# Hybrid gated encoder layer: branch gates computed after the memory attention as seven-product block pairs, u projection ahead of the attention

**Profiler page.** How to read it: one execution, slowest core, us unless ns; L and a number is a source line. 1 busy time by engine, 2 the same in 40 slices (tenths; PEclk the granted TensorE clock), 3 DMA queues, 4 the chain that set the end, 5 groups by cost and what they waited for, 6 DMA issues and landing times.

```text
span 2632.6 us, 35591 instructions; the slowest of 8 cores (2620.9 to 2632.6 us)
## 1 busy us (share of the span) xinstructions
PE 2589.2 (98%) x12477; PEld 1210.8 (46%) x12477; DVE 1044.8 (40%) x1820; ACT 709.2 (27%) x1331; POOL 275.0 (10%) x445
## 2 busy tenths in 40 slices
PE   7999999999999999999999999999999999999998
PEld 3444555444444444443444445544444444444443
DVE  6340574041754444443450008703065444444424
ACT  3221443243322121221121116523412112122113
POOL 1000132000000010101000002210000110010100
PEclk8999999999999999999999999999999999999999
DMA  9844979536645555555987644543453555555584
GB/s 199 179 75 78 154 133 181 87 73 106 163 69 83 86 80 82 84 86 84 267 187 168 141 76 97 105 88 66 74 91 61 81 84 82 87 81 84 85 201 163
DMA packets 87355, 292.95 MB, mean 111 GB/s; under 512 B 9744, under 2 KB 10128, under 8 KB 85392
## 3 DMA queue, kind: packets, MB, share of 16 engines
q0 software_dynamic: 60048, 201.75, 47.4%
q1 hardware_dynamic: 27136, 88.94, 11.1%
HBM read 472.45 MB, written 19.92 MB: 187 GB/s over the span
## 4 chain that ended last, share of the span: by engine, by line
PE 94%; DMA 3%; DVE 1%; issue 1%; ACT 0%; SPq 0%; POOL 0%; DVEq 0%; ACTq 0%; POOLq 0%
PE ps L600 69%; PE ps L838 21%; DMA RG<-wall 1%; PE ps L758 1%; PE ps L740 1%; DMA OT<-xs 1%; DMA HX<-xr 1%; PE ps L748 1%; PE ps L787 1%; PE ps L778 1%; PE ps L810 0%; DVE AR L1405 0%; DVE hT L1140 0%; DVE AR L1373 0%; POOL RG L1539 0%
## 5 line engine op out<-in xcount | busy, mean ns | idle before, releaser
L600 PE MATMUL ps<-hT,RG 128*128 128x512 bf16 (+1 forms) x4416 | 997.6, 379 | 3.4 <-ACT hT L903 2.5
L600 PEld LDWEIGHTS ps<-hT,RG 128*128 128x128 bf16 x4416 | 430.0, 98 | 488.7 <-issue 8.8
L600 PE MATMUL ps<-OT,RG 128*128 128x512 bf16 x2048 | 497.7, 382 | 14.0 <-DMA RG<-wall 14.0
L1539 POOL DMA_DIRECT2D RG<-wall x408 | 217.4, 536 | 2145.5 <-PE ps L600 1642.1
L838 PE MATMUL ps<-hT,RG 128*128 128x512 bf16 x1472 | 347.7, 379 | 0.0
L600 PEld LDWEIGHTS ps<-OT,RG 128*128 128x128 bf16 x2048 | 201.5, 98 | 260.3 <-issue 22.1
L838 PE MATMUL ps<-PER,RG 128*128 128x512 bf16 x1104 | 260.8, 379 | 0.5 <-DVE RG L1184 0.5
L600 PE MATMUL ps<-RG,hT 128*128 128x512 bf16 x1008 | 225.8, 381 | 0.0
L838 PEld LDWEIGHTS ps<-hT,RG 128*128 128x128 bf16 x1472 | 144.0, 98 | 173.7
L1275 DVE SCALAR_TENSOR_TENSOR AR<-OT 128x384 bf16<-128x384 f32 (+2 forms) x152 | 81.4, 578 | 241.7 <-ACT OT L1002 240.7
L600 PE MATMUL ps<-RG,AR 128*128 128x512 bf16 x800 | 173.2, 379 | 0.0
(11 more groups left out here) (187 smaller groups left out, 1714.1 us busy)
## 6 DMA issues: line engine op xcount, KB each, us to landing
RG<-wall POOLq DMA_DIRECT2D x312, 512.0 KB, 6.4
RG<-wall POOLq DMA_DIRECT2D x64, 384.0 KB, 5.0
GN<-row SPq DMA_DIRECT2D x32, 512.0 KB, 5.6
OT<-xr SPq DMA_DIRECT2D x16, 1024.0 KB, 20.9
y<-OT SPq DMA_DIRECT2D x30, 512.0 KB, 4.4
OT<-xs SPq DMA_DIRECT2D x8, 1024.0 KB, 11.8
HX<-xr SPq DMA_DIRECT2D x16, 512.0 KB, 5.7
RG<-wall POOLq DMA_DIRECT2D x32, 256.0 KB, 4.0
```

The lines of the kernel that those rows point to most:

```text
L600: ins = pe.matmul(psb(b, n), lhsT=lhsT, rhs=rhs, start=(i == 0), stop=(i == total - 1))
L1539: pool.dma_start(out=chunk(n)[:, 0:w], in_=wall[row * 128:(row + 1) * 128, 0:w]).then_inc(landed[SLOT_OF[n]], 16)
```

**Timings so far.**

| | value |
|---|---|
| time, median of 3 | 2633.52 us (2630.55 to 2637.81) |
| profiled execution: its own time, its span | 2634.39 us, 2632.6 us |
| spans of the 8 cores | 2620.9 to 2632.6 us |
| granted TensorE clock of the cores, share of full | 0.992 to 0.995 |
| PE busy | 2589.2 us, 98% of the span, 12,477 matmuls |
| DVE busy | 1044.8 us, 40% |
| ACT busy | 709.2 us, 27% |
| POOL busy | 275.0 us, 10% |
| chain that ended last | PE 94%, DMA 3%, DVE 1%, issue 1% |
| HBM read, written | 472.45 MB, 19.92 MB |

**Task.**

```python
h = rmsnorm(x, norm_gain)                               # x (4, 4096, 2048)
q_a, k_a, v_a, z_a, u_b, v_b, z_b, q_c, z_c, gates = split(h @ w_in)   # widths 1536, 512, 512, 1536,
                                                        # 1536, 1536, 1536, 1024, 1024, 3 * 2048
o_a = windowed_gqa_sink(q_a, k_a, v_a, sink) * silu(z_a)
o_b = gelu(u_b) * (w_s @ layernorm(gelu(v_b)) + b_s) * silu(z_b)      # w_s mixes 128-token chunks
o_c = memory_cross_attention(q_c, rmsnorm(mem), w_kv_mem) * silu(z_c)
g_a, g_b, g_c = split(sigmoid(gates))
merged = (o_a @ w_br_a) * g_a + (o_b @ w_br_b) * g_b + (o_c @ w_br_c) * g_c
return rmsnorm(x + merged @ w_out, final_gain)
```

**Modification.** All 32 z chunks are computed after the memory attention, as pairs 0 to 15 of the same block scheme that the merge gates use; merge gate pairs become 16 to 39, all of them by blocks, and only pair 0 is plain. The branch outputs are written without their z gate, and a new step `zp` multiplies them by it in place on VectorE. The u projection (Gelu) takes the place of z in front of the attention. The GpSimd products `rbz` and the VectorE products with z in `cpvm` are gone. The sums S1 and S2 are made in the v_b stage, S4 after the layernorm. The statistics of the second tile lie among pairs 1 to 8 and use one buffer. The spatial products are spread over pairs 2 to 13, and their four VectorE operations become one.

```diff
+Z_ORDER = [*range(12), *range(24, 32), *range(12, 24)]
+def pair_chunks(u):
+    if u >= 16:
+        return [("g", 2 * ((u - 16) // 3) + a, (u - 16) % 3) for a in range(2)]
+    return [("za", ch) if ch < 12 else ("zb", ch - 12) if ch < 24 else ("zc", ch - 24) for ch in Z_ORDER[2 * u:2 * u + 2]]
...
-    for ch in range(24):
+    for g in range(12):
         for s in range(2):
-            yield ("z", ch, s)
+            yield ("ub", g, s)
...
-        if i == 14:
-            for ch in range(24, 32):
-                for s in range(2):
-                    yield ("z", ch, s)
...
-    for g in range(12):
-        yield from weave([("ub", g, s, p) for s in range(2) for p in range(4)],
-                         [("sp", g - 2, s) for s in range(2)] if g >= 2 else [])
-        if tt == 0 and 1 <= g <= 8:
-            yield ("nstat", 2 * g - 2)
-            yield ("nstat", 2 * g - 1)
+    for i, (a, s) in enumerate(((0, 1), (1, 1), (0, 0), (1, 0))):
+        for p in range(4):
+            yield ("c", a, s, p)
+        if i:
+            yield ("zp", 0) + ((0, 1), (1, 1), (0, 0))[i - 1]
+    yield ("w", 1, 1)
+    yield ("gn", 0)
+    yield ("w", 1, 2)
+    yield ("zp", 0, 1, 0)
+    yield ("gn", 1)
+    yield ("w", 1, 5)
+    for u in range(1, 17):
+        yield ("w", u, 6)
+        if u > 1:
+            yield ("zp", u - 1, 0, 1)
+        if u < 16:
+            yield ("zp", u, 0, 0)
+        if 2 <= u <= 13:
+            yield ("sp", u - 2, 0)
+        yield ("w", u, 3)
+        yield ("w", u + 1, 1)
+        if u < 16:
+            yield ("zp", u, 1, 0)
+        if 2 <= u <= 13:
+            yield ("sp", u - 2, 1)
+        yield ("w", u, 7)
+        yield ("w", u + 1, 2)
+        if u < 16:
+            yield ("zp", u, 1, 1)
+        yield ("w", u + 1, 5)
+        yield ("w", u, 4)
+        if tt == 0 and 1 <= u <= 8:
+            yield ("nstat", 2 * u - 2)
+            yield ("nstat", 2 * u - 1)
...
@@ pe_program @@
+                        b = use(u % 2 if i in (1, 6, 7, 4) else 2 + u % 2 if i in (5, 3) else 4, nm)
+                        if i in (5, 6):
+                            pe.wait_ge(t_set, 4 * (39 * tt + u - 1) + (1 if i == 5 else 4))
...
@@ act_program @@
+                        act.activation(out=gate, in_=gate,
+                                       func=AF.Silu if u < 16 else AF.Sigmoid).then_inc(gate_set, 1)
...
                     elif kind == "nstat":
                         i = step[1]
-                        stg = view("HX", (i % 2) * 4096, 1024, F32)
-                        act.wait_ge(st_in[i % 2], 16 * (i // 2 + 1))
+                        stg = view("AR", 28672, 1024, F32)
+                        act.wait_ge(st_in, 16 * (i + 1))
                         act.activation(out=stg, in_=stg, func=AF.Square, accum_out=smc("st", i)).then_inc(st_sq, 1)
...
@@ dve_program @@
-                        dve.tensor_tensor(out=r2_of(dc), in0=rb_of(c)[:, s * 512:(s + 1) * 512], in1=oc,
-                                          op=ALU.mult).then_inc(dve_own, 1)
...
-                        for q in range(4):
-                            dve.scalar_tensor_tensor(
-                                out=t1[:, q * 128:(q + 1) * 128], in0=psb(b, 128, q * 128), scalar=smc("lng", g),
-                                in1=CC[:, g, :], op0=ALU.mult,
-                                op1=ALU.add).then_inc(*((evict[b], 1) if q == 3 else (cc_set, 1)))
+                        dve.scalar_tensor_tensor(
+                            out=t1.rearrange("p (q t) -> p q t", t=128),
+                            in0=psb(b, 512).rearrange("p (q t) -> p q t", t=128), scalar=smc("lng", g),
+                            in1=CC[:, g:g + 1, :].broadcast_to([128, 4, 128]), op0=ALU.mult,
+                            op1=ALU.add).then_inc(evict[b], 1)
...
+                    elif kind == "zp":
...
+                        dve.tensor_tensor(out=ot, in0=ot, in1=gate, op=ALU.mult).then_inc(z_mul, 1)
...
+                        if u < 39 and i in (6, 3, 7):
                             if i == 6:
-                                dve.wait_ge(*FULL[("w", tt, m, 5)])
-                            weight_sum(tt, m + 1, {6: 1, 3: 3, 7: 2, 4: 4}[i])
+                                dve.wait_ge(*FULL[("w", tt, u, 5)])
+                            weight_sum(tt, u + 1, {6: 1, 3: 3, 7: 2}[i])
+                        if 17 <= u < 39 and i == 4:
+                            weight_sum(tt, u + 1, 4)
+                        if 2 <= u <= 17 and i == 5:
+                            weight_sum(tt, u, 4)
...
@@ pool_program @@
-                        pool.tensor_tensor(out=rb_of(h), in0=rb_of(h), in1=OT[:, h * 1024:(h + 1) * 1024],
-                                           op=ALU.mult).then_inc(rbz_set, 1)
...
@@ sp_program @@
-                        elif i >= 2:
-                            sp.wait_ge(st_sq, i - 1)
-                        sp.dma_start(out=view("HX", half * 4096, 1024, F32),
+                        else:
+                            sp.wait_ge(st_sq, i)
+                        sp.dma_start(out=view("AR", 28672, 1024, F32),
                                      in_=xr_d[1024 + blk * 128:1024 + (blk + 1) * 128,
-                                              half * 1024:(half + 1) * 1024]).then_inc(st_in[half], 16)
+                                              half * 1024:(half + 1) * 1024]).then_inc(st_in, 16)
```

More of the change, by code:

```diff
@@ L93, in slot_side @@
     q = len(sc) // 4
-    return (sc[:2 * q] + den + pv[0] + pv[1] + sc[2 * q:3 * q] + pv[2] + sc[3 * q:] + last + pv[3])
+    return sc[:2 * q] + den + pv[0] + sc[2 * q:3 * q] + pv[1] + sc[3 * q:] + last + pv[2]
 OUT_ORDER = [[(c, tb) for c in range(4) for tb in range(8)],
@@ L167, in steps @@
                 yield ("v", lb, p)
[L168 removed]
+    for g in range(12):
         for s in range(2):
[L170 to L172 removed]
+            yield ("ub", g, s)
+        if tt == 0 and g in (4, 6, 8, 10):
+            yield ({4: "normh", 6: "normm", 8: "rstdhm", 10: "cc"}[g],)
     if tt == 0:
@@ L189, in steps @@
     yield ("ln",)
-    for g in range(12):
-        yield from weave([("ub", g, s, p) for s in range(2) for p in range(4)],
-                         [("sp", g - 2, s) for s in range(2)] if g >= 2 else [])
-        if tt == 0 and 1 <= g <= 8:
-            yield ("nstat", 2 * g - 2)
-            yield ("nstat", 2 * g - 1)
+    for i, (a, s) in enumerate(((0, 1), (1, 1), (0, 0), (1, 0))):
[32 more added lines that the diff above has]
+            yield ("nstat", 2 * u - 1)
     if tt == 0:
         yield ("nspread",)
[L199 to L205, removed]
+    for u in range(17, 40):
+        side = iter(branch_parts(u - 17))
+        for e in FIRST_ORDER if u == 17 else WINO_ORDER[len(branch_parts(u - 17))]:
+            yield next(side) if e == "b" else ("w", u, int(e))
     if tt == 0:
@@ L237, in chunks_of @@
         return [("vb", step[1], step[3])]
-    if kind == "g":
-        return [("g", step[2], 0)]
+    if kind == "c":
+        return pair_chunks(0)[step[1]:step[1] + 1]
     if kind == "w":
-        m = step[1]
-        return [("g", 2 * (m // 3) + a, m % 3) for a in range(2)]
+        return pair_chunks(step[1])
     if kind == "b":
@@ L260 @@
 PARTS_OF = [[0], [1], [2], [3], ["4a", "4b"], ["5a", "5b"], [6], [7], ["4a"], ["4b", "5a"]]
-SLOT_ORDER = ((0, 1, 6, 7, 2, 3, 4, 5), (2, 3, 6, 7, 0, 1, 4, 5))
+SLOT_ORDER = (2, 3, 6, 7, 0, 1, 4, 5)
 SLOT_OF, TURN_OF, BEFORE = {}, {}, {}
+PAIR_OF = {nm: (u, a) for u in range(40) for a, nm in enumerate(pair_chunks(u))}
 def place_chunks():
@@ L299, in place_gates @@
         for step in steps(tt):
+            if step == ("w", 17, 1):
+                free.append(4)
             if step[0] == "w" and step[2] in GATE_FROM:
                 buf[(tt, step[1]) + GATE_FROM[step[2]]] = free.pop(0)
+            if step[0] == "zp":
+                free.append(buf[(tt,) + step[1:]])
             if step[0] == "b" and step[4] == NK[step[1] % 3] // 4 - 1:
-                free.append(buf[(tt, step[1], step[2], step[3])])
+                free.append(buf[(tt, step[1] + 16, step[2], step[3])])
     return buf
@@ L311 @@
 GATE_BUF = place_gates()
+GATES = [(tt,) + step[1:] for tt in range(2) for step in steps(tt) if step[0] == "w" and step[2] in (2, 3, 7)]
+GATE_AT = {(tt, u) + WINO_GATE[i]: n + 1 for n, (tt, u, i) in enumerate(GATES)}
+Z_AT = {e: n + 1 for n, e in enumerate([(tt,) + step[1:] for tt in range(2) for step in steps(tt) if step[0] == "zp"])}
 def build_program():
@@ L392, in build_program @@
         s_own, t_set, gate_set = sem("s_own"), sem("t_set"), sem("gate_set")
-        st_in = [sem("st_in%d" % i) for i in range(2)]
+        st_in = sem("st_in")
         st_sq, st_sum, st_root, dg_set = sem("st_sq"), sem("st_sum"), sem("st_root"), sem("dg_set")
@@ L452, in build_program @@
         CC = PER[:, 9728:12800].bitcast(F32).rearrange("p (g t) -> p g t", t=128)
```

(156 more changed lines are left out.)

119 lines of the change are left out of this document (49 added, 70 removed), and 6 rows, old and new, of the table STORE0.

**Predicted.** TensorE was taken to bound the kernel wherever the change acts. Saved matmuls of -55 us plus statistics waits of 32 gave -23; with 2 or 3 us won at the first spatial product, 2608 us, range 2588 to 2625.

**After the run.** The changed kernel took 2606.55 and 2609.03 us, against 2634.3 us for the kernel before (median of 4), a ratio of 0.99 with a 95% interval of 0.9875 to 0.9925: 26.5 us faster. The profiled execution took 2606.55 us with a span of 2605.0 us.

A forecast was written before the change was run, and what follows sets the result against it.

The forecast's parts named there:

- 256 matmuls at 0.2145 us, 55 us, all on the path: Both tiles: the change takes 16 products of eight matmuls out of each tile, saving 55 us of TensorE time.
- Fourteen VectorE operations of about 0.69 us, 9.7 us, fit into a pair of 12.4 us without a wait: Tightly packed pairs: VectorE's 9.7 us of work per pair fits, with no wait of TensorE for it.
- The second load of each pair holds up product 7, about 4 us a time, 32 us in all: First tile's statistics pairs: one buffer delays ScalarE's copy of product 6, so TensorE waits eight times, costing 32 us.
- 2 or 3 us won at the first spatial product: At the first spatial product: a further gain of 2 or 3 us.
- The way to the other side, one more us per pair by handoffs: 32 new pairs, both tiles: handoffs between three engines cost another us each, 32 us in all, giving 2643 us.

The follow-up runs named there:

- run 16: Not a run label: in "on other cores of that run 16 matmuls", "that run" is the changed kernel's and 16 counts matmuls.

**Why the prediction was right, and where its split was off.**

The prediction was 2608 us; 2606.55 and 2609.03 were measured, against 2634.3 before. The outcome is the difference of two things. The change takes 256 matmuls of 128x512 away from a TensorE that was busy for 98% of the span, worth 56 us. Some 32 us of that was given back because the statistics of the second tile were moved into the tight new stage with one buffer in place of two. The load of every second square held up ScalarE, and with it TensorE, eight times; the granted clock of TensorE fell to half behind most of these waits. That the total came out within a microsecond is in part luck: the waits were smaller than forecast, and slow matmuls that the forecast did not have made up for it.

- **256 matmuls at 0.2145 us, 55 us, all on the path.** Right. With 256 matmuls put back into the changed kernel, its statistics loaded one per pair, the time rose from 2576.1 to 2632.3 us, by 56.2 us, to within 0.1% of the kernel before.
- **Fourteen VectorE operations of about 0.69 us, 9.7 us, fit into a pair of 12.4 us without a wait.** Right. A pair lasts 12.53 us and holds up to fifteen of them. With the statistics loaded one per pair TensorE was busy for all of the 135 us from 520 to 655, with VectorE at 78%.
- **The second load of each pair holds up product 7, about 4 us a time, 32 us in all.** Right as a mechanism and in the total, but not in its parts. Product 7 accumulates in the bank that holds product 6, so it waits until ScalarE has copied product 6 out, and ScalarE comes to that only after both squares. The forecast had 3.9 us of ScalarE's work and 5.1 us of load against 5.4 us in which TensorE is busy elsewhere, so a wait 1.5 us shorter than the load, 3.6 us, and 0.4 us for VectorE catching up. On the slowest core the load kept ScalarE for 3.9 to 5.9 us, 4.9 on average, the wait was 2.12 us shorter than that each time, and no wait for VectorE followed. Over all eight, the waits are only 22.3 us, 2.8 each, and not 32. The term that the forecast lacked is 11.0 us of matmuls at half the granted clock behind six of the waits; on average of the eight cores the two are 21.6 and 9.9 us. They add up in full: ScalarE's work before the copy and TensorE's matmuls before the next wait both start from the end of product 4, and the slow matmuls (products 7 and 2) come ahead of it, so they do not shorten the next wait. Loading one block of the statistics per pair gave 31.7 us back, and so did leaving out every second load (31.7 us as well, with half of the statistics left out), so the loads caused both parts.
- **The slow matmuls could have been read beforehand.** On its slowest core the kernel before has one wait of this size, of 2.75 us before its first spatial product, and the sixteen matmuls behind it took 5.30 us where sixteen take 3.62.
- **2 or 3 us won at the first spatial product.** Not confirmed. The wait is not in the trace after, but no run isolates it. It stood at 2.6 to 2.9 us on four cores of the kernel before and at 0 to 1.2 us on the others. The kernel with the 256 matmuls put back has all of the change but the saved matmuls and the crowded loads, and at 2632.3 us it is 2.0 us below the 2634.3 us of before, which is within the interval of its ratio (0.9981 to 1.0004).
- **The way to the other side, one more us per pair by handoffs.** It did not occur: tile 1, which has the same sixteen pairs and no statistics, ran without a gap in the windows from 1775 to 1975 us.

No run gave the changed kernel a second buffer for its statistics, so it is not shown that two buffers would have removed the waits in the new order. That one buffer costs by itself is shown in the old order: the kernel before with one buffer in place of two took 2667.35 us, 33 us more.

The fall of the clock can be set beside the Trainium skill, "TensorE: Matmul & The Clock Gate", section "HAM oscillation — how this bites in real kernels": repeated waits for DMA between bursts of matmuls let the gate close, and the next burst begins at half speed. This trace agrees, with 0.50 granted in the 2 us behind a wait of 3.68 us, though here the DMA was waited for by ScalarE and TensorE waited for ScalarE. The eight gaps, one per pair, are also what the Trainium skill, "Perfetto Trace Analysis", section "Optimization Strategy", names as consistent bubbles, which can mean too few buffers. The run with one buffer in the old kernel agrees, with 33 us; the buffer that was missing was that of the loads for ScalarE, and not one of TensorE's own.

**What to carry to other kernels.**

When a stage on a saturated engine is made shorter, look at what else was moved into it: here a side task of 16 loads took back more than half of the gain, and giving each load one period of the loop to land made it free without a second buffer. Price a single buffer by its turnaround (here 1.25 us of work and 3.9 to 5.9 of load) against the time in which the waiting engine must serve someone else, and remember that an engine which serves in order makes every later reader wait too. Where TensorE will wait again and again, look in the trace of before for a wait of the same length and price the matmuls behind it as well. Check a stage's length from the count of its matmuls before concluding that its banks hide a stall.

**What the runs showed of the hardware.**

- On the slowest core of the changed kernel, behind waits of 2.40 to 3.79 us the granted clock of TensorE fell to half for some 3 to 6 us, and 16 matmuls took 5.0 to 6.6 us in place of 3.61; behind the waits of 1.82 and 1.95 us in the same stage it stayed at full. The length of the wait does not decide it alone: on other cores of that run 16 matmuls took 5.30 us behind a wait of 1.96 us and 3.61 us behind one of 3.35 us, and with one buffer in the kernel before they took 3.61 us behind one of 3.62 us.
- These slow matmuls added to the waits: each of the seven periods between the eight stretches was 12.53 us, the wait, the excess over 3.61 us and another 0.16 us (0.15 to 0.17).
- One VectorE operation over 512 columns out of PSUM took 0.747 us, where four over 128 columns had taken 1.12 us together, at 0.342 us each.
